# Differential attention heads: the two maps joined on VectorE before they are turned

### What does this kernel compute?

```python
def diff_attention(q, k, v, q_pos, k_pos, lam):
    q1, q2 = q[..., :DIFF_HEAD_DIM], q[..., DIFF_HEAD_DIM:]
    k1, k2 = k[..., :DIFF_HEAD_DIM], k[..., DIFF_HEAD_DIM:]
    dist = jnp.abs(q_pos[:, None] - k_pos[None, :]).astype(jnp.float32)
    bias = -alibi_slopes(DIFF_HEADS)[:, None, None] * dist
    mask = (k_pos // CHUNK)[None, :] <= (q_pos // CHUNK)[:, None]
    def attn_map(qc, kc):
        s = jnp.einsum('bqhd,bkhd->bhqk', qc, kc).astype(jnp.float32) * scale + bias
        return jax.nn.softmax(jnp.where(mask, s, -jnp.inf), axis=-1)
    w = attn_map(q1, k1) - lam * attn_map(q2, k2)
    return jnp.einsum('bhqk,bkhd->bqhd', w, v.astype(jnp.float32))
```

### What was edited?

VectorE takes `maps[0] = maps[1] * c + maps[0]`, with the per-row factor `c = sign1 * ls0 / ls1` (a new function `merged`), and the turn uses one diagonal, `ident / ls0`, on the joined map. The four extra queries' map, its statistics and its diagonal are kept and contracted with all 128 rows instead of the 8 used ones.

```diff
--- before.py
+++ after.py
@@ -349,7 +349,7 @@
         down_end, where[0] = where[0], down_at
         cst = at("cst", [P, N_CONST], F32)
         tri = at("tri", [P, 3, P], F32R)
-        D = at("D", [P, 2, P], F32)
+        D = at("D", [P, P], F32)
         D_tail = at("D_tail", [P, TAIL], F32)
         hq = at("hq", [P, KC, MQ], F32)
         kadd = at("kadd", [P, PAST], F32)
@@ -1111,11 +1111,9 @@
                     pe.wait_ge(dwl_ready, 3 * e + g)
                 for x, kb in enumerate(GROUPS[g]):
                     kc, c0 = slice(kb * P, (kb + 1) * P), x * MQ
-                    for m in range(2):
-                        pe.matmul(DT[:, c0:c0 + P], maps[:, e % 2, m, kc], D[:, m, :], start=x == 0 and m == 0, stop=m == 1,
-                                  skip_group_check=True)
-                    last = pe.matmul(DT[:, c0 + P:c0 + MQ], maps[0:2 * TAIL, e % 2, 2, kc], D_tail[0:2 * TAIL, :],
-                                     start=False, stop=True, skip_group_check=True)
+                    pe.matmul(DT[:, c0:c0 + P], maps[:, e % 2, 0, kc], D[:], start=x == 0, stop=True, skip_group_check=True)
+                    last = pe.matmul(DT[:, c0 + P:c0 + MQ], maps[:, e % 2, 2, kc], D_tail[:], start=False, stop=True,
+                                     skip_group_check=True)
                 last.then_inc(dt_full, 1)
 
             def diff_values(e, g):
@@ -1601,10 +1599,9 @@
                 evac_high(finished(NSTEP, 1), early)
 
             def exps(e, r):
-                rows = slice(0, P if r < 2 else 2 * TAIL)
                 act.wait_ge(nm_ready, 3 * e + r + 1)
-                act.activation(maps[rows, e % 2, r, :], maps[rows, e % 2, r, :], ACT.Exp, scale=SLOPES[e], bias=nm[rows, r:r + 1],
-                               accum_out=ls[rows, r:r + 1]).then_inc(de_done, 1)
+                act.activation(maps[:, e % 2, r, :], maps[:, e % 2, r, :], ACT.Exp, scale=SLOPES[e], bias=nm[:, r:r + 1],
+                               accum_out=ls[:, r:r + 1]).then_inc(de_done, 1)
 
             def turned_hi(e, g):
                 w = MQ * len(GROUPS[g])
@@ -2208,31 +2205,36 @@
 
             def biased(e, r):
 
-                rows = slice(0, P if r < 2 else 2 * TAIL)
                 dve.wait_ge(ds_full, 3 * e + r + 1)
                 dve.wait_ge(dist_in, 16)
                 if e >= 2:
                     dve.wait_ge(dt_full, 3 * (e - 1))
-                dve.tensor_tensor_reduce(maps[rows, e % 2, r, :], DS[r].rearrange("p a b -> p (a b)")[rows, :],
-                                         dist[rows, r // 2, :], 1.0, -3.0e38, ALU.add, ALU.max,
-                                         mx[rows, r:r + 1]).then_inc(ds_read, 1)
+                dve.tensor_tensor_reduce(maps[:, e % 2, r, :], DS[r].rearrange("p a b -> p (a b)"),
+                                         dist[:, r // 2, :], 1.0, -3.0e38, ALU.add, ALU.max,
+                                         mx[:, r:r + 1]).then_inc(ds_read, 1)
                 dve.wait_ge(ds_read, 3 * e + r + 1)
-                dve.tensor_scalar(nm[rows, r:r + 1], mx[rows, r:r + 1], -SLOPES[e], None, ALU.mult).then_inc(nm_ready, 1)
+                dve.tensor_scalar(nm[:, r:r + 1], mx[:, r:r + 1], -SLOPES[e], None, ALU.mult).then_inc(nm_ready, 1)
+
+            def merged(e):
+
+                dve.wait_ge(de_done, 3 * e + 2)
+                dve.reciprocal(rl[:, 0:2], ls[:, 0:2]).then_inc(coef_ready, 1)
+                dve.wait_ge(coef_ready, 4 * e + 1)
+                dve.scalar_tensor_tensor(coef[:, 1:2], rl[:, 1:2], signs[:, 1:2], ls[:, 0:1], ALU.mult, ALU.mult).then_inc(coef_ready, 1)
+                dve.wait_ge(coef_ready, 4 * e + 2)
+                dve.scalar_tensor_tensor(maps[:, e % 2, 0, :], maps[:, e % 2, 1, :], coef[:, 1:2], maps[:, e % 2, 0, :],
+                                         ALU.mult, ALU.add)
 
             def diagonals(e):
 
-                tail = slice(0, 2 * TAIL)
                 dve.wait_ge(de_done, 3 * e + 3)
-                dve.reciprocal(rl[:, 0:2], ls[:, 0:2])
-                dve.reciprocal(rl[tail, 2:3], ls[tail, 2:3]).then_inc(coef_ready, 1)
-                dve.wait_ge(coef_ready, 2 * e + 1)
-                dve.tensor_tensor(coef[:, 0:2], rl[:, 0:2], signs[:, 0:2], ALU.mult)
-                dve.tensor_tensor(coef[tail, 2:3], rl[tail, 2:3], signs[tail, 2:3], ALU.mult).then_inc(coef_ready, 1)
-                dve.wait_ge(coef_ready, 2 * e + 2)
+                dve.reciprocal(rl[:, 2:3], ls[:, 2:3]).then_inc(coef_ready, 1)
+                dve.wait_ge(coef_ready, 4 * e + 3)
+                dve.tensor_tensor(coef[:, 2:3], rl[:, 2:3], signs[:, 2:3], ALU.mult).then_inc(coef_ready, 1)
+                dve.wait_ge(coef_ready, 4 * e + 4)
                 dve.wait_ge(dt_full, 3 * e)
-                for m in range(2):
-                    dve.tensor_scalar(D[:, m, :], ident, coef[:, m:m + 1], None, ALU.mult)
-                dve.tensor_scalar(D_tail[tail, :], tail_rows[tail, :], coef[tail, 2:3], None, ALU.mult).then_inc(d_ready, 1)
+                dve.tensor_scalar(D[:], ident, rl[:, 0:1], None, ALU.mult)
+                dve.tensor_scalar(D_tail[:], tail_rows, coef[:, 2:3], None, ALU.mult).then_inc(d_ready, 1)
 
             def turned_lo(e, g):
                 w = MQ * len(GROUPS[g])
@@ -2277,6 +2279,7 @@
                 if e:
                     turned_lo(e - 1, 1)
                 evacuate(FILL_DIFF[e][2])
+                merged(e)
                 diagonals(e)
                 key_low(e + 1)
                 tail_low(SB_UNITS + e + 1)
@@ -2290,6 +2293,7 @@
                 if g == 2:
                     late_lo(0)
                 biased(3, g)
+            merged(3)
             head_out(2)
             diagonals(3)
             sub_scale(1)
```

### What did one profiled run look like?

The page is one execution under the profiler, slowest core; times in us unless marked ns, Lnnn a source line. Parts: engine busy times, 40 slices in busy tenths (PEclk is TensorE's granted clock), DMA queues, the critical chain, the costliest instruction groups (busy, mean ns, idle before and its releaser), DMA issues.

```text
span 1234.0 us, 16037 instructions; the slowest of 8 cores (1226.6 to 1234.0 us)
## 1 busy us (share of the span) xinstructions
PE 1163.2 (94%) x6204; PEld 996.4 (81%) x6204; DVE 777.0 (63%) x1102; ACT 510.4 (41%) x868; POOL 342.8 (28%) x244
## 2 busy tenths in 40 slices
PE   6959999999999999999999979799999999889996
PEld 4647888888888888888888757689999878789996
DVE  5945666666666666666665687656655344578875
ACT  5723333333333333333332355444543323577762
POOL 0222222222223322223222157422313220312201
PEclk9979999999999999999999979999999989989998
DMA  6100121211111111111111520310213004278870
GB/s 205 44 26 26 55 59 58 61 60 52 52 53 52 59 53 52 52 52 52 52 52 52 171 73 1 135 58 25 101 41 101 18 27 145 74 267 270 270 247 19
DMA packets 47101, 102.32 MB, mean 83 GB/s; under 512 B 5552, under 2 KB 18224, under 8 KB 46896
## 3 DMA queue, kind: packets, MB, share of 16 engines
q1 hardware_dynamic: 47024, 101.28, 26.2%
HBM read 99.13 MB, written 2.13 MB: 82 GB/s over the span
## 4 chain that ended last, share of the span: by engine, by line
PE 79%; DVE 7%; issue 3%; ACT 2%; DMA 1%; POOL 1%; SPq 0%; DVEq 0%; ACTq 0%; POOLq 0%
PE ps L834 17%; PE ps L836 17%; PE ps L835 17%; PE ps L1010 11%; PE ps L1137 6%; PE ps L1138 6%; PE ps L1038 2%; DMA raw<-w_v 1%; PE ps L1115 1%; DVE x L1846 1%; PE ps L981 1%; PE ps L1160 1%; DVE resid L1840 1%; DVE sq L1829 1%; DVE wl L2253 1%
## 5 line engine op out<-in xcount | busy, mean ns | idle before, releaser
L834 PE MATMUL ps<-operands_a,op_hi 128*128 128x512 f32 x344 | 138.1, 401 | 25.0 <-DVE op_lo L1769 13.6
L1769 DVE TENSOR_TENSOR op_lo<-op_sum,op_hi 128x512 fp32r<-128x512 f32 x126 | 95.8, 774 | 101.3 <-POOL op_sum L2414 101.3
L2420 POOL TENSOR_TENSOR hidden<-hidden,rstd 128x512 f32<-128x512 f32 x44 | 68.0, 1545 | 288.4 <-ACT hidden L1381 288.4
L836 PE MATMUL ps<-operands_a,op_lo 128*128 128x512 f32 x344 | 136.3, 396 | 0.0
L835 PE MATMUL ps<-operands_a,op_hi 128*128 128x512 f32 x344 | 136.2, 396 | 0.0
L834 PE MATMUL ps<-hidden_r,wdh 128*128 128x512 f32 x320 | 124.6, 389 | 0.8 <-DVE wdl L1810 0.8
L836 PE MATMUL ps<-hidden_r,wdl 128*128 128x512 f32 x320 | 124.5, 389 | 0.0
L835 PE MATMUL ps<-hidden_r,wdh 128*128 128x512 f32 x320 | 124.5, 389 | 0.0
L1900 DVE TENSOR_TENSOR y<-ps,y 128x1024 f32<-128x1024 f32 x72 | 87.7, 1218 | 54.1 <-PE ps L836 54.1
L1344 ACT ACTIVATE hidden<-ps 128x512 f32<-128x512 f32 x84 | 50.1, 598 | 169.4 <-PE ps L836 167.8
L1137 PE MATMUL ps<-o,wh 128*128 128x264 f32 x416 | 104.4, 289 | 6.0 <-DVE o L2326 3.7
(11 more groups left out here) (269 smaller groups left out, 2751.4 us busy)
## 6 DMA issues: line engine op xcount, KB each, us to landing
raw<-wg SPq DMA_DIRECT2D x22, 512.0 KB, 4.7
raw<-wu SPq DMA_DIRECT2D x22, 512.0 KB, 4.7
raw<-wd SPq DMA_DIRECT2D x22, 512.0 KB, 4.7
wd_raw<-wd SPq DMA_DIRECT2D x80, 128.0 KB, 2.5
a_raw<-wg SPq DMA_DIRECT2D x22, 256.0 KB, 3.6
a_raw<-wu SPq DMA_DIRECT2D x22, 256.0 KB, 4.1
op_sum<-wg SPq DMA_DIRECT2D x21, 256.0 KB, 3.5
op_sum<-wu SPq DMA_DIRECT2D x21, 256.0 KB, 2.7
```

What stands on the lines that cost most here:

```text
L834: pe.matmul(out, wa, xa, start=start, stop=False, skip_group_check=True)
L836: return pe.matmul(out, wb, xa, start=False, stop=stop, skip_group_check=True)
L1769: dve.tensor_tensor(op_lo[:, op_slot(op), :, :], op_fp32(op), op_hi[:, op_slot(op), :, :].bitcast(F32), ALU.subtract).then_inc(op_ready, 1)
L2420: pool.tensor_tensor(g, g, rstd[:, tile(t)], ALU.mult).then_inc(scaled_silu, 1)
```

### How long did it take before?

| | before |
|---|---|
| time, median of 3 runs (lowest to highest) | 1235.79 us (1231.87 to 1237.78) |
| the profiled execution: its own time, its span on the slowest core | 1235.77 us, 1234.0 us |
| spans of the eight cores | 1226.6 to 1234.0 us |
| TensorE matmul busy | 1163.2 us (94%) |
| VectorE busy | 777.0 us (63%) |
| ScalarE busy | 510.4 us (41%) |
| GpSimd busy | 342.8 us (28%) |
| first and last diagonal matmul (L1115) | 971.8 us, 1063.0 us |
| TensorE busy, 1009 to 1028 us | 19.00 us of 19.00 |
| TensorE busy and granted clock, 992 to 1009 us | 15.22 us of 17.00, 0.80 |

### What happened to the run time?

Run time stayed within half a per cent, up by 0.26%.

| | before | after |
|---|---|---|
| median of 20 runs each | 1235.78 us | 1239.05 us |
| ratio after to before | | 1.0026, 95% interval 1.0016 to 1.0035 |
| the profiled execution: its own time, its span | 1235.77 us, 1234.0 us | 1235.69 us, 1233.9 us |
| TensorE busy, 948 to 1079 us (core 4) | 123.79 us | 117.21 us |
| granted clock in that stretch (core 4) | 0.97 | 0.90 |

The change made the kernel slightly slower, by 0.26%. The profiled execution of after is the fastest of its 20, and lies 3.4 us under their median.

What follows compares the result with a forecast made beforehand. TensorE, almost never free in the differential heads, was taken as the bound: 10.2 us saved less 4.9 us of waits gives 1235.8 to 1230.5 us; half a microsecond added for the clock, 1231 us predicted, range 1223 to 1238.

Steps and rivals of the forecast that it cites:

- One matmul fewer gives 0.32 us a block, and the tail over 128 rows costs nothing: Turn of 32 key blocks: one 128-column matmul fewer saves about 10.2 us in all; the 128-row tail is free.
- 4.9 us of longer waits: TensorE idles longer behind VectorE: 1.35 us in head 0, 1.1 head 1, 1.4 head 2, 1.0 before the last.
- Half a microsecond for the clock: TensorE's clock in the differential heads: half a microsecond added to the summed time of 1230.5 us.
- the way to the other side: Longer waits bring half clock in three more places, 10 us, ending near 1241 us; slower by over 0.5% had 0.10.
- What the change takes from TensorE shows in the end: Differential heads: TensorE is almost never free, so its 10.2 us less work shortens the kernel, less the waits opened.
- The added pass: VectorE, per head: one pass over 128x1024 at 1.22 us, standing ahead of the work that TensorE waits for.

### Why was the prediction wrong?

The prediction was 1231 us, range 1223 to 1238, from 10.2 us of TensorE time saved, 4.9 us of new waits and half a microsecond for the clock. It measured 1239.05 us against 1235.78 us, a ratio of 1.0026 (1.0016 to 1.0035): the other way, and 1 us outside the range. The main cause is TensorE's clock. The join of the two maps lengthens VectorE's work ahead of what TensorE waits for; in and behind the longer waits TensorE was granted half its clock (1.2 GHz), and a core lost 14.9 us to that in the differential heads in the mean, where it had lost 2.6 us. With the waits kept as long but filled with useless matmuls, the changed kernel lost 0.9 us of clock and took 1227.72 us.

- **"One matmul fewer gives 0.32 us a block, and the tail over 128 rows costs nothing."** Missed, in size, to the kernel's good. A block (the turn of 128 keys) fell from 0.95 to 0.45 us, 16 us in all instead of 10.2. Only 0.22 us of it is the matmul taken away: with the second matmul kept and the four extra queries' matmul, the tail, alone set to 128 rows a block took 0.67 us. The other 0.28 us came from the tail's row count. The 0.64 us that the forecast split in two were not two equal matmuls: 0.11 us of them went with the 8-row matmul that follows. That half of the change alone gave 1227.84 us. It is luck that this error hid a part of the next ones: without it the forecast would have been further off.
- **"4.9 us of longer waits."** The mechanism was right, the size too small: 7.4 us. The wait for the keys' low half grew by 1.9 us (forecast 1.35), that for the low half of the turned map by 1.9 us in the second head (1.1) and 1.6 us in the third (1.4), the one ahead of the last head's first turn is 1.4 us (1.0). A fifth, of 1.0 us, ahead of the third head's first product with the values, wasn't foreseen; a wait of 1.4 us for GpSimd's split gave way to one of 1.0 us for VectorE's. Part of the error is that TensorE itself arrives earlier, by more than was counted: 0.5 us at the wait in the second head. In the first head two tiny VectorE operations behind the pass took 0.30 and 0.45 us, which at their fastest take 0.16 and 0.22 us.
- **"Half a microsecond for the clock."** This is the step that turned the sign. It was 12.4 us. The prediction had read one half-clock stretch in the kernel before, behind a wait of 1.78 us in the second head, and named three more such stretches as the way to the other side, at 1241 us, and then gave a time slower by over 0.5% a chance of 0.10 and left the clock almost out of the sum. It is what came: one such stretch on seven of the eight cores before, four on seven of them after. Only the cost was 12.4 us and not the 10 us named. The sum with measured terms is -16.0 + 7.4 + 12.4 = +3.8 us; measured were +3.3 us.
- **"What the change takes from TensorE shows in the end."** It didn't, for the matmul that was taken away. With it put back as a product with zeros TensorE had 7 us more to do, and the kernel took 1239.70 us, a ratio of 1.0039 (1.0023 to 1.0055) and so the same within the intervals, with 6.4 us of clock lost instead of 14.9. What a thinner TensorE schedule saved went into lost clock.
- **The added pass is priced well, its place isn't.** It took 1.28 us (forecast 1.22). With it left out the kernel took 1228.20 us, about 10.5 us less for 5.1 us of passes. With the same instructions in an order that puts the low halves TensorE waits for ahead of most of the join and the diagonals, the kernel took 1230.07 us; with that order and the waits filled, 1220.76 us.

The Trainium skill, page "TensorE: Matmul & The Clock Gate", section "HAM oscillation — how this bites in real kernels", tells of kernels whose waits between bursts of matmuls let the clock be throttled again and again, so that the price of a wait is more than its length. These traces agree: 7.4 us of waits came with 12.4 us of clock, though the waits here are for VectorE and the page's are for DMAs.

The Trainium skill, page "TensorEngine Tiling (Array Packing)", section "Key Properties", says that changing the tiling mode drains TensorE. That fits the turn, where an 8-row matmul stood between 128-row ones and the block lost 0.28 us when all had 128 rows; that a drain is what happens there was not shown by itself.

What stays open: what decides whether the clock falls behind a given wait. In the change core 6 has the same waits of 1.6 and 1.0 us around the third head's turn as the others and keeps its full clock there. With the tail alone set to 128 rows every core waits 2.3 us at one place in the second head; six cores were granted half clock there and two were not. How the lost clock divides between longer waits and thinner work is open too. The stretch around the third head's turn, 6.6 us of loss in the mean, goes on all eight cores when the second matmul is put back, but the two waits there fall to 1.2 and 0.3 us with it, so the run does not part the two. Why this stretch lasts longest is not shown.

### What carries over to other kernels?

On an engine with a clock that follows its work, a wait has two prices, its own length and the slow passes in and behind it. Where the trace already shows one half-clock stretch behind a short wait, count one as likely for each wait that a change lengthens or opens. Read it from the granted clock and the passes done in a stretch (49 against 78 here), and not from busy time. Place added work behind whatever TensorE waits for. Where one part of a change gives a gain of its own (the tail with all rows, 7.6 us), time it alone.

### What did the runs show of the hardware?

- An 8-row, 4-column matmul between 128-row ones held TensorE 0.31 us; the same with 128 rows, most of them multiplied by zeros, 0.14 us, and the 128-column pair ahead of it 0.53 instead of 0.64 us. Filling rows made it faster.
- Useless matmuls put into waits made an 8-core kernel faster by 11.0 us (1238.74 to 1227.72 us).
- VectorE's 128x1 product took 0.16 us in one head and 2.14 us in another, and ended at 996.19 us, when GpSimd's 128x1024 subtraction ended (996.17 us). GpSimd's timeline there:

```profile
992.86 3.31 POOL L2448 TENSOR_TENSOR wl<-raw,wh 128x1024 fp32r<-128x1024 f32 x1 [15.56 <-ACT wh L1297]
```

  It seems to go both ways: this subtraction took 3.31 us beside the added pass (992.66 to 993.94 us), and 2.40 us at this place in the kernel before. Before, VectorE's two 128x128 diagonals took 3.24 us at this place and 0.48 us in the first head, and the operation behind them started at 995.98 us, when a GpSimd subtraction ended. So the long VectorE operation is no cost that is new with the change. That the one engine holds the other is read from such ends only; no run here took GpSimd's operation away.
